# Two heads at a time in the dilated attention, and negated scores in both attentions

### What is the reference?

```python
# block 2
s = jnp.einsum('bqhd,bkhd->bhqk', qi, kf) * scale
s = jnp.where(mask[None, None], s, -jnp.inf)
p = jax.nn.softmax(s, axis=-1)
return jnp.einsum('bhqk,bkhd->bqhd', p, v)
...
# block 3, dilated_band, for (window, dilation) in ((128, 1), (512, 4), (2048, 16))
scores = jnp.where(valid, scores + bias, -jnp.inf)
m = jnp.max(scores, axis=-1)
p = jnp.exp(scores - m[..., None])
den = jnp.sum(p, axis=-1)
num = jnp.einsum('bdhnqk,bdhnke->bdhnqe', p, vw)
...
scale = jnp.exp(maxs - jnp.max(maxs, axis=0))
out = sum(scale * nums) / sum(scale * dens)
attn = rms_norm(out, attn_out_g)        # over the 64 of each head
```

### Which lines change?

In the dilated attention a unit is now two heads and 128 queries, in parts of at most four key tiles. The two heads' score products take rows 0 to 63 and 64 to 127 of q and k as they stand, into two banks, and the values products take output partitions 0 to 63 and 64 to 127, so that the output is born with channels on the partitions. The zeroing of X, the staging of q, the scaling of the outputs by the reciprocal sum and the turning back of the outputs are gone. VectorE copies the turned exponentials of the first head, ScalarE those of the second. The sum of the exponentials enters the variance (eps times its square is added to the mean square of the unscaled output), the mean squares are made on TensorE by a product with two columns, and the reciprocal deviation is spread by products with the identity. In both attentions the scores come negated (scale and bias tables have the other sign), the minimum is taken, and it is the bias of exp(-score + min), with no negation between.

```diff
-            mla_dve = steps("mla_vector", by_pair("qcos qsin q", "", ("max", 2), ("neg", 2), ("pt", 0), ("recip", 0), ("gated", -2)), 4)
+            mla_dve = steps("mla_vector", by_pair("qcos qsin q", "", ("min", 2), ("pt", 0), ("recip", 0), ("gated", -2)), 4)
...
                         scored = p_exp(n)[:, 0:(LENGTHS[n] + 1) * P]
-                        act.wait_ge(*now(mla_dve, f"neg{n}"))
-                        nc.scalar.activation(scored, scored, ACT.Exp, bias=neg_max[:, n % 4:n % 4 + 1],
+                        act.wait_ge(*now(mla_dve, f"min{n}"))
+                        nc.scalar.activation(scored, scored, ACT.Exp, scale=-1.0, bias=row_least[:, n % 4:n % 4 + 1],
                                              accum_out=row_sum[:, n % 4:n % 4 + 1]).then_inc(*mla_act.did(f"exp{n}_{e}"))
...
                         v.wait_ge(*now(mla_pe, f"s{n}"))
                         nc.vector.tensor_tensor_reduce(p_exp(n)[:, 0:(b + 1) * P], score_bank(n)[:, 0:(b + 1) * P],
-                                                       causal_row[:, (NT - 1 - b) * P:], 1.0, -3e38, ALU.add, ALU.max,
-                                                       one(row_max)).then_inc(*mla_dve.did(f"max{n}_{e}"))
-                        v.wait_ge(*now(mla_dve, f"max{n}"))
-                        nc.vector.tensor_scalar(one(neg_max), one(row_max), -1.0, None, ALU.mult).then_inc(*mla_dve.did(f"neg{n}_{e}"))
+                                                       causal_row[:, (NT - 1 - b) * P:], 1.0, 3e38, ALU.add, ALU.min,
+                                                       one(row_least)).then_inc(*mla_dve.did(f"min{n}_{e}"))
                     if 0 <= g < NT:
...
+            UNITS = [(pair, b) for pair in range(4) for b in BLOCK_ORDER]
+            NU = len(UNITS)
+            parts_of = lambda n: [(a, min((UNITS[n][1] + 1) * P, a + HALF)) for a in range(0, (UNITS[n][1] + 1) * P, HALF)]
+            PART_AT = [sum(len(parts_of(i)) for i in range(n)) for n in range(NU)]
+            behind = lambda at: {8 * (pair + 1) + at: pair for pair in range(3)}
+            MS_AT, VAR_AT, RECIP_AT, SPREAD0_AT, SCALE0_AT, SPREAD1_AT, SCALE1_AT = (behind(at) for at in (1, 2, 3, 3, 4, 5, 5))
+            VTURN_AT = {8 * (pair - 1) + 6 + half: (pair, half) for pair in range(1, 4) for half in range(2)}
+            VTOK_AT = {g + 1: what for g, what in VTURN_AT.items()}
+
...
+            out_squares = [norm_sums[:, n].rearrange("p j t -> p (j t)") for n in range(2)]
+            bias_rows = [kept.rearrange("p (e t) -> p e t", e=2), C[:, 4:6, :]]
+            p_rows = lambda n, e: X[:, 4 + n // 2 % 2, e * HALF:(e + 1) * HALF] if n % 2 else X[:, 2 * (n // 2 % 2) + e, :]
+            p_cols = lambda n, e: B[:, 7, e * HALF:(e + 1) * HALF] if n % 2 else X[:, 6 + e, :]
+            dilated_bank = lambda n, i, e: bank[:, 2 * ((PART_AT[n] + i) % 2) + e, :]
+            out_rows = bank[:, 7, 0:P]
+            mean_squares = bank[:, 6, 0:16]
...
-            pool.memset(X[:, :, :], 0.0).then_inc(*dil_zero.did("zeroed"))
-            pool.wait_ge(*dil_zero.all())
-            for pair in range(4):
-                pool.wait_ge(*qk_dve.after(0, f"scaled{pair}"))
-                for e, name in enumerate(("low", "high")):
-                    rows = slice(64 * e, 64 * e + 64)
-                    nc.gpsimd.tensor_copy(q_staged(pair, e)[rows], A[rows, pair, :]).then_inc(*dil_pool.did(f"{name}{pair}"))
-                    pool.wait_ge(*dil_pool.after(0, f"{name}{pair}"))
             for pair in range(4):
                 for e in range(2):
-                    pool.wait_ge(*(dil_dve.after(0, f"max{16 * (pair - 1) + 8 * e + 7}") if pair else qk_pe.after(0, "spread7")))
-                    pool.dma_start(kept[:, e * SEQ:(e + 1) * SEQ], io["dilated_bias"][2 * pair + e]).then_inc(bias_landed[e], 16)
-            pool.wait_ge(*dil_act.all())
+                    pool.wait_ge(*(dil_dve.after(0, f"max{8 * (pair - 2) + 7}_{len(parts_of(7)) - 1}_1") if pair >= 2 else qk_pe.after(0, "spread7")))
+                    pool.dma_start(bias_rows[pair % 2][:, e, :], io["dilated_bias"][2 * pair + e]).then_inc(bias_landed[e][pair % 2], 16)
+            pool.wait_ge(*dil_dve.all())
...
+            def values_turned(pair, half, b):
                 for n in range(4):
                     at = (4 * half + n) * P
-                    mm = nc.tensor.transpose(bank[:, b, n * P:(n + 1) * P], src[:, at:at + P], ident[:, :])
-                mm.then_inc(*dil_pe.did(f"{name}{pair}_{half}"))
-
-            def out_turned(pair, half, b):
-                pe.wait_ge(*dil_dve.after(0, f"oscale{pair}"))
-                turned_half("oturn", b, o_heads[pair % 2], half, pair)
-            turned_half("vturn", 3, B[:, 0, :], 0, 0)
-            turned_half("vturn", 7, B[:, 0, :], 1, 0)
-            last_in_bank3 = dil_act.after(0, "vtok0_0")
-            for g in range(-2, NB + 1):
-                if g + 2 < NB:
-                    n = g + 2
-                    pair, e, b = BLOCKS_3[n]
-                    pe.wait_ge(*dil_pool.after(0, ("low", "high")[e] + str(pair)))
-                    if n >= 2:
-                        pe.wait_ge(*dil_dve.after(0, f"max{n - 2}"))
-                    for a in range(0, (b + 1) * P, HALF):
-                        z = min((b + 1) * P, a + HALF)
-                        mm = nc.tensor.matmul(score_bank(n)[:, a:z], q_staged(pair, e)[:, b * P:(b + 1) * P], A[:, pair + 4, a:z],
-                                              start=True, stop=True)
-                    mm.then_inc(*dil_pe.did(f"s{n}"))
-                if 0 <= g < NB:
-                    pair, e, b = BLOCKS_3[g]
-                    pe.wait_ge(*dil_act.after(0, f"exp{g}"))
-                    pe.wait_ge(*(dil_dve.after(0, f"pt{g - 2}") if g >= 2 else dil_act.after(0, "vtok0_1")))
-                    for k in range(b + 1):
-                        mm = nc.tensor.transpose(turn_rows(g)[:, k * P:(k + 1) * P], p_rows(g)[:, k * P:(k + 1) * P], ident[:, :])
-                    mm.then_inc(*dil_pe.did(f"turn{g}"))
+                    mm = nc.tensor.transpose(bank[:, b, n * P:(n + 1) * P], B[:, pair, at:at + P], ident[:, :])
+                mm.then_inc(*dil_pe.did(f"vturn{pair}_{half}"))
+
+            def scores(n, i):
+                pair, b = UNITS[n]
+                if i >= len(parts_of(n)):
+                    return
+                before = PART_AT[n] + i - 2
+                if before >= 0:
+                    m = max(k for k in range(NU) if PART_AT[k] <= before)
+                    pe.wait_ge(*dil_dve.after(0, f"max{m}_{before - PART_AT[m]}_1"))
+                a, z = parts_of(n)[i]
+                for e in range(2):
+                    rows = slice(64 * e, 64 * e + 64)
+                    mm = nc.tensor.matmul(dilated_bank(n, i, e)[:, 0:z - a], A[rows, pair, b * P:(b + 1) * P], A[rows, pair + 4, a:z],
+                                          start=True, stop=True)
+                mm.then_inc(*dil_pe.did(f"s{n}_{i}"))
+
+            def rows_turned(n, i):
+                if i >= len(parts_of(n)):
+                    return
+                a, z = parts_of(n)[i]
+                for e, copied in enumerate((dil_dve, dil_act)):
+                    if i == 0:
+                        pe.wait_ge(*dil_act.after(0, f"exp{n}_{e}"))
+                    if i:
+                        pe.wait_ge(*copied.after(0, f"pt{n}_{i - 1}"))
+                    elif n:
+                        pe.wait_ge(*copied.after(0, f"pt{n - 1}_{len(parts_of(n - 1)) - 1}"))
+                    for at in range(a, z, P):
+                        mm = nc.tensor.transpose(bank[:, 4 + e, at - a:at - a + P], p_rows(n, e)[:, at:at + P], ident[:, :])
+                    mm.then_inc(*dil_pe.did(f"turn{n}_{i}_{e}"))
+
+            def heads_out(n):
+                pair, b = UNITS[n]
+                last = len(parts_of(n)) - 1
+                pe.wait_ge(*dil_dve.after(0, f"pt{n}_{last}"))
+                pe.wait_ge(*dil_act.after(0, f"pt{n}_{last}"))
+                if n:
+                    pe.wait_ge(*dil_act.after(0, f"square{n - 1}"))
+                if n % 8 == 0:
+                    pe.wait_ge(*dil_act.after(0, f"vtok{pair}_1"))
+                for k in range(b + 1):
+                    for e in range(2):
+                        rows = slice(64 * e, 64 * e + 64)
+                        mm = nc.tensor.matmul(out_rows[rows], v_heads[pair % 2][:, k, rows], p_cols(n, e)[:, k * P:(k + 1) * P],
+                                              start=(k == 0), stop=(k == b), skip_group_check=True)
+                mm.then_inc(*dil_pe.did(f"o{n}"))
+
+            def heads_mean(pair):
+                pe.wait_ge(*dil_act.after(0, f"square{8 * pair + 7}"))
+                if pair < 3:
+                    pe.wait_ge(*dil_act.after(0, f"vtok{pair + 1}_1"))
+                else:
+                    pe.wait_ge(*dil_dve.after(0, "scale2_1"))
+                for b in range(NT):
```

(228 more changed lines are left out.)

87 lines of the change are left out of this document (15 added, 72 removed).

### What did one profiled run look like?

The page is one execution under the profiler, slowest core; times in us unless marked ns, Lnnn a source line. Parts: engine busy times, 40 slices in busy tenths (PEclk is TensorE's granted clock), DMA queues, the critical chain, the costliest instruction groups (busy, mean ns, idle before and its releaser), DMA issues.

```text
span 4421.7 us, 45760 instructions
## 1 busy us (share of the span) xinstructions
PE 4282.6 (97%) x19204; PEld 2247.7 (51%) x19204; DVE 1722.3 (39%) x2821; ACT 846.8 (19%) x1603; POOL 799.8 (18%) x528
## 2 busy tenths in 40 slices
PE   8999999999998999999999999889999999999999
PEld 4458444444444446664444444664489544444444
DVE  4635363333325223332699331453533422222301
ACT  2114130000002113221232211443134200000000
POOL 5212043324200210000263200000000022212310
PEclk9999999999999999999999999999999999999999
DMA  5420001111111110000111120001000121111121
GB/s 194 162 85 1 29 29 43 43 48 38 48 38 70 44 73 13 13 20 29 38 38 38 38 76 31 31 15 60 33 37 4 49 76 38 48 48 38 68 77 45
DMA packets 52572, 215.52 MB, mean 49 GB/s; under 512 B 5857, under 2 KB 7393, under 8 KB 50449
## 3 DMA queue, kind: packets, MB, share of 16 engines
q1 hardware_dynamic: 47808, 168.58, 10.9%
q0 software_dynamic: 4560, 44.02, 2.6%
HBM read 193.71 MB, written 18.87 MB: 48 GB/s over the span
## 4 chain that ended last, share of the span: by engine, by line
PE 90%; DVE 5%; ACT 2%; POOL 1%; issue 1%; DMA 1%; SPq 0%; DVEq 0%; POOLq 0%; ACTq 0%
PE bank L474 31%; PE bank L183 29%; PE bank L2719 4%; PE bank L2537 4%; PE bank L1700 2%; PE bank L1753 2%; PE bank L2730 2%; PE bank L1736 1%; PE bank L1739 1%; PE bank L2480 1%; PE bank L2461 1%; PE bank L1716 1%; PE bank L2660 1%; PE bank L2708 1%; DVE ABC L2994 1%
## 5 line engine op out<-in xcount | busy, mean ns | idle before, releaser
L183 PE MATMUL bank<-H,ring 128*128 128x512 f32 x1920 | 836.4, 596 | 11.4 <-ACT H L371 5.4
L183 PEld LDWEIGHTS bank<-H,ring 128*128 128x128 f32 x1920 | 365.9, 191 | 472.1 <-issue 455.9
L183 PE MATMUL bank<-ABC,ring 128*128 128x512 f32 x1200 | 520.8, 594 | 3.0 <-POOL ABC L1654 2.6
L183 PEld LDWEIGHTS bank<-ABC,ring 128*128 128x128 f32 x1200 | 227.2, 191 | 287.0 <-issue 280.5
L474 PE MATMUL bank<-H,ring 128*128 128x512 f32 x736 | 323.4, 592 | 0.8 <-ACT ABC L1799 0.8
L2067 DVE SCALAR_TENSOR_TENSOR bank<-ABC,params,bank 128x1024 f32<-128x1024 f32 x184 | 237.3, 1290 | 8.0
L474 PEld LDWEIGHTS bank<-H,ring 128*128 128x128 f32 x736 | 139.8, 190 | 177.1 <-issue 177.1
L474 PE MATMUL bank<-H,X 128*128 128x512 f32 x400 | 179.9, 592 | 0.7 <-POOL H L825 0.7
L474 PE MATMUL bank<-X 128*128 128x512 f32 x400 | 179.9, 592 | 0.2 <-POOL X L464 0.2
L2537 PE MATMUL bank<-H 64*64 64x64 f32 x5088 | 168.0, 219 | 9.6 <-DVE H L3126 6.2
L2537 PEld LDWEIGHTS bank<-H 64*64 64x64 f32 x5088 | 158.8, 135 | 14.5 <-DVE H L3126 5.3
(11 more groups left out here) (534 smaller groups left out, 6075.8 us busy)
## 6 DMA issues: line engine op xcount, KB each, us to landing
ABC<-in_ada SPq DMA_DIRECT2D x48, 512.0 KB, 5.4
ring<-in_gu SPq DMA_DIRECT2D x44, 512.0 KB, 4.2
ring<-in_up SPq DMA_DIRECT2D x32, 512.0 KB, 4.1
ring<-in_down SPq DMA_DIRECT2D x32, 512.0 KB, 4.3
ring<-in_conv_in SPq DMA_DIRECT2D x24, 512.0 KB, 4.2
ring<-in_ffn SPq DMA_DIRECT2D x16, 704.0 KB, 4.8
ring<-in_proj SPq DMA_DIRECT2D x16, 512.0 KB, 5.8
ring<-in_mix SPq DMA_DIRECT2D x16, 512.0 KB, 4.4
```

Source lines behind the costliest of these rows:

```text
L183: mm = nc.tensor.matmul(bank[:, 2 * (m % 2) + h, :], ring[:, s % RING, k * P:(k + 1) * P], rhs(k)[:, h * HALF:(h + 1) * HALF], start=(k == ...
```

### What were the times without the change?

| what | value |
|---|---|
| median of 3 runs | 4432.93 us (4424.25 to 4434.91) |
| profiled execution | 4423.68 us, span 4421.7 us, granted clock 0.991 |
| TensorE busy over the span | 4282.6 us (97%) |
| VectorE, ScalarE, GpSimd busy | 1722.3, 846.8, 799.8 us (39%, 19%, 18%) |
| dilated attention in the span | about 2790 to 2985 us |
| causal attention in the span | about 1630 to 2020 us |
| ScalarE, read of a 128x512 bank in the dilated stage | 588 ns each |

### What was expected?

TensorE was taken to bound the dilated stage (174.4 of 195.0 us busy); about 43 us less work, partly given back, left 155 to 165 us, 35 saved, plus 3 in the causal stage: 4395 us, range 4376 to 4418.

### What happened to the run time?

New time over old: 0.9858, so faster.

The changed kernel takes 4368.11 us in the median (4367.1 to 4368.25) against 4433.92 us (4424.25 to 4437.36) before: a ratio of 0.9858, 95% interval 0.9847 to 0.987, or 65.8 us less. The range on record ended at 4376 us. The two traces differ by less, 4421.7 against 4366.4 us of span, 55.3 us; the other 10 us are taken up with the last experiment.

A forecast was written before the change was run, and what follows sets the result against it.

The forecast's parts named there:

- The step that failed: Dilated stage: with TensorE at about 135 us, interlocking engines keep the stage at 155 to 165 us, 35 saved.
- three engines now interlock over fewer, longer units: Dilated stage after the change: the reason given for a stage of 155 to 165 us against about 135 of TensorE.
- waits for the scaled output: Dilated stage: the 17.7 us that TensorE waits for the scaled output mostly vanish.
- only the second pass of one head overlaps the first of the next: TensorE's paired heads in the dilated stage: sixteen passes in nine slots, a ratio of 1.78.
- the scores: Dilated score products on TensorE: 63 us become three slots of four, 47 us, 16 less.
- The product of weights and values: Dilated stage on TensorE: 73.6 us become 80 slots of 109 ns per pair, 35 us, 39 less.
- The causal attention's negations: Causal stage: 64 negations on VectorE go, 9.8 us, but behind a longer score product; counted as 3 us.
- The strongest rival: Dilated stage: row halves writing different banks do not overlap; stage some 205 us, kernel 4443; slower given 0.04.
- That rival's other half: Dilated stage, same rival: ScalarE's chain of copy, keep, square and exponentials starves TensorE; no separate size or chance.

The follow-up runs named there:

- the last experiment: The kernel before the change, with no edit, run once more for a trace of a usual execution: 4428.74 us.

### Why was the prediction wrong?

The prediction said 4395 us, 4376 to 4418; measured were 4368.1. The direction was right and the saving was nearly twice the one foretold, 65.8 against 38 us.

**The main cause.** The dilated stage, which is the dilated attention of block 3, went from 195.3 to 140.1 us: TensorE's work in it fell by 39.4 us and its waiting by 15.8. Two things did that. First, the two heads of a unit run on opposite halves of TensorE at once: with both heads' scores put on the same rows the kernel took 4408.5 us, and with both outputs on the same partitions 4395.8. Second, TensorE stopped waiting for ScalarE: idle time in the stage fell from 22.0 to 6.2 us, because copies and output reads now stand ahead of the exponentials in ScalarE's queue. With that order alone (the output's scaling ahead of the exponential) put into the old kernel it took 4407.6 us instead of 4433.0, with 7.9 us of idle time in the stage; with the exponentials put first again in the new kernel it took 4424.1 us. These effects do not add up: undone one at a time in the new kernel they cost 40 (10 of it with a lower clock), 28 and 56 us, more than the 65.8 gained. With the exponentials first the stage took 194.3 us in spite of its paired heads, and with the order changed but no pairing 180.0, against 140.1 with both: the pairing paid only together with the order. That VectorE lost its negations and half of the copies in this stage was not tried by itself.

**The step that failed.** The prediction put TensorE's work after the change at about 135 us (its own terms, 174.4 less 43, give 131; measured were 133.9). It then kept 20 to 30 us on top, on the ground that three engines now interlock over fewer, longer units, and so had the stage at 155 to 165 us. It measured 6.2 us between stage and work, and the stage was 20 us under the middle of that forecast. The argument was made from the busy sums of the engines, without following the order of one engine's queue; there the diff had turned round the very order that made the 17.7 us of waits for the scaled output. VectorE and ScalarE came to 80 and 97 us in the stage, not 95 and 120, but the new kernel with the exponentials first shows that sums don't decide it: there ScalarE had the same work, and TensorE waited 35.7 us for one of its copies. The prediction called those waits mostly gone and then gave them back unmeasured.

**The overlap was mis-sized in both directions.** In a later stage a pass of 64x64 matmuls with 128 columns came to 61 ns as busy time divided by count, and the ratio of 109 to 61 ns, 1.78, was read as "only the second pass of one head overlaps the first of the next", nine slots for sixteen passes. From start to start, one group of 32 such passes takes 1.75 us in that trace, which is sixteen slots of 0.109: every pair of passes overlaps there, and the 61 ns hold the end of each group that the next one covers. In the dilated stage the overlap is full too, with a fixed time more for each group: four 512-column passes in 1.06 us, that is two slots of 0.437 and 0.19 us, where three slots would be 1.31. So the scores saved 25.0 us where 16 were foretold. The product of weights and values saved 26.4 where 39 were, since its 73.6 us of busy time before counted overlaps with its neighbours; from start to start it was 63.5. The two errors nearly cancel, which is luck: 39.4 us less work in the stage against 43 foretold. The Trainium skill, page "TensorEngine Tiling (Array Packing)", section "Overview", gives up to twice the speed for a small dimension of at most 64; the trace agrees, with 1.80 for 512 columns (1.91 against 1.06) and 1.92 for the values (3.64 against 1.90).

**The clock was left out.** The prediction subtracted a stage's saving, read from one trace, from a median of 4433. The stage of that trace took 195.3 us at clock 0.99; another execution of the old kernel spent 199.2 us in it, at 0.97. Thirteen runs of the old kernel spread over 13 us along with their mean clock (0.988 to 0.991), four of the new one over 1.2 us at 0.990 to 0.991. The traces account for 55.3 of the 65.8 us; the remaining 10.5 go with the clock. They also decide the range: 55.3 us off the old median would be 4378.6 us, just inside 4376 to 4418. In which stages all of it lies is open, and whether the change itself has a part in it; so is why the old kernel with the causal part of the change alone, whose waits for the scaled output are 17.5 us, as before, ran at 0.991 to 0.992 too.

**What held.** TensorE bounds the stage. The causal attention's negations were worth 3 us by the prediction and 2.6 by the trace of that part alone. The strongest rival, row halves that do not overlap when they write different banks, fell: the two heads' scores write different banks, and four passes took two slots. That rival's other half, ScalarE's chain starving TensorE, did come once the exponentials were put first, with 35.7 us of waits.

### What carries over to other kernels?

Two products that use half the rows or half the output partitions of TensorE each are worth putting side by side in one queue: a group of such passes took 1.06 us instead of 1.91 here with half the rows, and 1.90 instead of 3.64 with half the output partitions. Before trading busy sums of engines, write down for one period what stands ahead of what in each in-order queue, and put what TensorE waits for next ahead of work that is needed two periods later; that order alone was worth 15 us of the stage in the old kernel and, with the clock that fell among the waits, 54 in the new. Read the cost of short matmul groups from start to start, not from busy sums, and look at the granted clock of several runs before subtracting from a median.

### What the hardware did that was not expected

Two 64-row score products that write different banks overlapped fully although each comes as two passes: 1.06 us for four passes of 512 columns, 0.42 for four of 128, which is two slots and about 0.2 us a group.

The price of a wait was more than its length. With the exponentials first in ScalarE's queue and 32 us more of idle time in the stage, TensorE's own work there took 22.5 us more, and the mean clock from 2780 to 2980 us was 0.88, where the changed kernel has 0.99 over its stage. But a low clock also came almost without waits: with both heads' scores on the same rows TensorE was busy 138.5 of 140 us at a clock of 0.95, and then 38 of 39 at 0.82. What sets it there is not settled by these runs.
